# A decoder block on 8 cores: modulation rows summed in four column groups, one factor op, three more half-row buffers

**Profiler page.** One profiled execution on the slowest core, in us unless ns is written; L12 is line 12 of the kernel. 1 busy time (PEld: TensorE's weight loads), 2 busy tenths in 40 slices (PEclk: granted clock), 3 DMA queues, 4 the chain that ended last, 5 costly groups with the idle time before them and its releaser, 6 DMA issues.

```text
span 770.7 us, 8029 instructions; the slowest of 8 cores (758.6 to 770.7 us)
## 1 busy us (share of the span) xinstructions
PE 602.3 (78%) x2770; PEld 290.1 (38%) x2770; DVE 519.2 (67%) x1191; ACT 219.4 (28%) x544; POOL 257.4 (33%) x240
## 2 busy tenths in 40 slices
PE   3799998998889999788998656778783838386665
PEld 3745663454434444465644523334310102011111
DVE  5706677899938876688642393885977686864445
ACT  1317534323241201356512222312121222220002
POOL 0100172614410034488363204243352515264310
PEclk9579999999899999999999886797988978789999
DMA  8999785796639889677699998999999999999994
GB/s 255 320 338 330 237 228 210 223 299 222 189 132 338 307 274 334 226 254 247 199 313 341 325 342 286 298 329 337 335 341 344 329 337 342 341 338 332 331 359 182
DMA packets 36651, 224.32 MB, mean 291 GB/s; under 512 B 4673, under 2 KB 5057, under 8 KB 19201
## 3 DMA queue, kind: packets, MB, share of 16 engines
q0 software_dynamic: 27072, 153.63, 60.4%
q1 hardware_dynamic: 9536, 70.16, 26.9%
q10 hardware_dynamic: 2, 0.02, 0.0%
HBM read 223.27 MB, written 0.52 MB: 290 GB/s over the span
## 4 chain that ended last, share of the span: by engine, by line
PE 37%; DMA 36%; DVE 13%; issue 6%; ACT 4%; POOL 3%; SPq 1%; another core or an unknown queue 0%; DVEq 0%; POOLq 0%; ACTq 0%
DMA h_room<-in_experts,eid 14%; DMA ring<-in_experts,eid 10%; PE ps L570 5%; DMA pair_room<-in_w_ada_rest 5%; PE ps L1112 5%; PE ps L560 4%; PE ps L532 4%; PE ps L594 3%; DMA ring<-in_w_ada_cols 3%; DMA ada_room<-in_w_out 2%; PE ps L1002 2%; PE ps L1025 2%; POOL ada_row L2020 2%; DVE ring L1822 1%; PE ps L973 1%
## 5 line engine op out<-in xcount | busy, mean ns | idle before, releaser
L1112 PE MATMUL ps<-h_room 128*32 128x512 f32 x144 | 69.5, 704 | 55.2 <-DVE h_room L1968 55.2
L1112 PE MATMUL ps<-kv_room,h_room 128*32 128x512 f32 x108 | 55.7, 664 | 30.5 <-DVE h_room L1968 29.0
L2107 POOL DMA_INDIRECT h_room<-in_experts,eid x36 | 43.9, 1220 | 106.4 <-PE ps L1112 83.0
L2068 POOL DMA_INDIRECT ring<-in_experts,eid x36 | 38.4, 1065 | 94.7 <-DVE eid L1811 56.4
L1987 DVE CUSTOM_DVE_ANT_0 h_room<-h_room,ada_row 128x1024 f32<-128x1024 f32 x36 | 44.0, 1222 | 29.7 <-DMA h_room<-in_experts,eid 29.6
L1475 ACT ACTIVATE h_room<-h_room 128x1 f32<-128x1 f32 x96 | 18.5, 201 | 159.0 <-DVE h_room L1987 148.5
L2020 POOL TENSOR_TENSOR ada_row<-ada_row,pair_room 128x512 f32<-128x512 f32 x32 | 42.7, 1333 | 62.0 <-ACT pair_room L1214 60.6
L1112 PE MATMUL ps<-ring,h_room 128*32 128x512 f32 x132 | 54.0, 618 | 10.8 <-DVE h_room L1968 10.7
L560 PE MATMUL ps<-h_room,ring 128*128 128x512 f32 x128 | 59.3, 609 | 0.0
L570 PE MATMUL ps<-ring,h_room 128*128 128x512 f32 x128 | 56.5, 595 | 0.0
L2107 POOL DMA_INDIRECT kv_room<-in_experts,eid x27 | 31.7, 1173 | 67.9 <-PE ps L1112 52.1
(11 more groups left out here) (334 smaller groups left out, 1098.7 us busy)
## 6 DMA issues: line engine op xcount, KB each, us to landing
ada_room<-in_w_ada_rest POOLq DMA_DIRECT2D x8, 1024.0 KB, 7.5
pair_room<-in_w_ada_rest POOLq DMA_DIRECT2D x16, 512.0 KB
ada_room<-in_w_query SPq DMA_DIRECT2D x4, 2048.0 KB
ring<-in_w_ada_cols SPq DMA_DIRECT2D x3, 2048.0 KB, 19.7
ring<-in_w_gate SPq DMA_DIRECT2D x3, 2048.0 KB, 21.6
ring<-in_w_query SPq DMA_DIRECT2D x3, 2048.0 KB
h_room<-in_xT SPq DMA_DIRECT2D x16, 256.0 KB, 16.1
ring<-in_w_up SPq DMA_DIRECT2D x2, 2048.0 KB
```

What stands on the lines that cost most here:

```text
L1112: last = pe.matmul(ps[tokens, half, :], diag[j % DIAGS], rows[j % ROWBUFS][:, D + half * HALF:D + (half + 1) * HALF], start=(j < GROUPS), ...
L2068: pool.indirect_dma_start(early_rows[early_buffer(t)], None, half_rows, bass.IndirectOffsetOnAxis(ap=eid[:, NPICK - 2 * ETILES + t:NPICK - ...
L2107: pool.indirect_dma_start(rows[j % ROWBUFS], None, I["experts"], bass.IndirectOffsetOnAxis(ap=eid[:, j:j + 1], axis=0)).then_inc(sem(row_s ...
```

**Starting point.**

| what | us |
|---|---|
| time, median of 3 runs (range) | 771.08 (768.37 to 771.13) |
| the profiled execution, its own time | 772.5 |
| its span, slowest core (all cores) | 770.7 (758.6 to 770.7) |
| TensorE busy | 602.3 (78%) |
| VectorE busy | 519.2 (67%) |
| GpSimd busy | 257.4 (33%) |
| ScalarE busy | 219.4 (28%) |
| DMA, mean over the span | 291 GB/s, 224.32 MB |

**Reference program.**

```python
ada = silu(c) @ w_ada + b_ada                       # one row of 6 x 1024
shift1, scale1, gate1, shift2, scale2, gate2 = split(ada, 6)
h = rmsnorm(x, g_pre_mix) * (1 + scale1) + shift1
y = token_mixer(h)                                  # stick-breaking and top-256 attention, two gates, w_up, w_out
x = x + gate1 * rmsnorm(y, g_post_mix)
h = rmsnorm(x, g_pre_ffn) * (1 + scale2) + shift2
y = peer_ffn(h)                                     # w_query, keys, 8 heads x 16 experts of 16384, gathered rows
x = x + gate2 * rmsnorm(y, g_post_ffn)
```

**Change tried.**

- `sum_parts` puts the four modulation rows into four groups of 32 partitions (32 columns of the ones matrix each), all in two PSUM banks, in eight products that are issued once. `factor_parts` multiplies them all in one VectorE operation: (sum + 0 or 1) x gain or 1, from a `g_parts` tile with one gain row in each group.
- The result, `compact`, is spread to 128 partitions where it is used: `spread_part` for rows 0, 2, 1 and 3. Rows 0 and 3 are copied to SBUF by ScalarE, rows 2 and 1 are read from PSUM.
- The first up product of the early tokens stands ahead of the sums, and three times three `fill` steps around it instead of two behind.
- Three areas of `ada_row` serve as half-row buffers 21 to 23 of the early tokens' gathers; the first gathers cycle through nine buffers instead of six, and three more of the second half's gathers are issued during attention.
- The load of the fourth block of w_query is asked for after the first output product and no longer after the first scores.
- In `early_y` four of the products are moved behind the turn of h2.
- Several one-time semaphores are merged (not shown).

```diff
 NTILES = PH * HEAD_TILES
-FIRST_BUFS = 6
-LAST_FIRST_BUFS = (5, 0, 1, 2, 3)
-SECOND_BUFS = (19, 20, 6, 7, 8, 9, 12, 13, 18, 10, 11, 14, 15, 16, 17, 4, 0, 1, 2, 3, 6, 7, 8, 9, 12, 13, 10, 11, 14, 15, 16, 17)
-EARLY_IN_STEP = ((34, 35, 36, 17), (37, 38, 18, 19), (39, 40, 20, 21), (32, 22, 23, 24, 33), (25, 26, 27), (28, 29, 30), (31,))
-EARLY_AFTER = tuple(range(41, 64))
-EARLY_SIGNALS = tuple(f"row_in{b}" for b in range(16)) + ("g_rows_in", "ada_in0", "ada_in1", "ada_half_in0", "ada_half_in1")
+FIRST_BUFS = (0, 1, 2, 3, 4, 5, 21, 22, 23, 0, 1, 4, 2, 3, 5)
+CYCLE_BUFS = (0, 1, 2, 3, 5)
+EARLY_ROWS_ROOM = 6
+SECOND_BUFS = (19, 20, 6, 7, 8, 9, 12, 13, 18, 21, 22, 23, 10, 4, 11, 14, 15, 16, 17, 0, 1, 2, 3, 6, 7, 8, 9, 12, 13, 10, 11, 14)
+EARLY_IN_STEP = ((34, 35, 36, 17), (37, 38, 18, 19), (39, 40, 20, 21), (32, 22, 23, 24, 33), (25, 26, 27, 41), (28, 29, 30, 42), (31, 43))
+EARLY_AFTER = tuple(range(44, 64))
+EARLY_SIGNALS = tuple(f"row_in{b}" for b in range(16)) + ("g_rows_in", "ada_in0", "ada_in1", "ada_half_in0", "ada_half_in1",
+                                                        "row_in16", "row_in17", "row_in18")
 ROW_SIGNALS = ("row_in4", "ada_in1", "ada_half_in0") + tuple(f"row_in{b}" for b in (6, 7, 8, 9, 10, 0, 1, 2))
 EARLY_END = (56, 60, 64, 68)
+PART3_AT = 72
 
 ADA_RING = 3
...
     last_chunk = kv(8 * D, CHUNK)
     out_room = lambda k: kv((4 if k == 3 else 8 + k) * D, D)
...
+    h2_of = lambda g: ada_row[:, (0, 1, 3)[g - 1] * D:((0, 1, 3)[g - 1] + 1) * D]
+    compact = ada_row[:, 2 * D:3 * D]
+    part0_room, part3_room = kv(5 * D, D), kv(8 * D, D)
     own_group = lambda g: slice(g * EARLY, (g + 1) * EARLY)
...
-    g_rows = [kv((5 + n) * D, D) for n in range(3)]
+    g_parts = kv(5 * D, D + 1)
 
...
 
-        if t < 16:
-            return t % FIRST_BUFS
-        return LAST_FIRST_BUFS[(t - 16) % 5] if t < ETILES else SECOND_BUFS[t - ETILES]
+        if t < len(FIRST_BUFS):
+            return FIRST_BUFS[t]
+        return CYCLE_BUFS[(t - len(FIRST_BUFS)) % len(CYCLE_BUFS)] if t < ETILES else SECOND_BUFS[t - ETILES]
 
     last_use = lambda t: max([i for i in range(t) if early_buffer(i) == early_buffer(t)], default=None)
...
@@ -448,10 +455,10 @@
             load("q0", I["w_query"][0])
             sp.wait_ge(sem("early_dot_done"), ETILES)
             sp.dma_start(x_own, I["x_own"]).then_inc(sem("x_own_in"), 16)
+            sp.wait_ge(sem("out_first_done"), 1)
+            load("q3", I["w_query"][3])
             sp.wait_ge(sem("y_half_done"), 2)
             load("q1", I["w_query"][1])
-            sp.wait_ge(sem("s_done"), 2)
-            load("q3", I["w_query"][3])
             sp.wait_ge(sem("qp_done"), 3)
             load("q2", I["w_query"][2])
...
@@ -703,14 +710,21 @@
                                 skip_group_check=True)
                 last.then_inc(sem("early_pe"), 1)
 
-            def sum_parts(n, b):
-
-                if n >= 2:
-                    pe.wait_ge(sem("ada_halves_summed"), 1)
-                else:
-                    pe.wait_ge(sem("ada_summed"), DVE_PIECES)
+            def sum_parts():
+
+                pe.wait_ge(sem("ada_summed"), DVE_PIECES)
+                pe.wait_ge(sem("ada_halves_summed"), 1)
                 for half in range(2):
-                    last = pe.matmul(bank(b + half), consts["ones"], ada_row[:, n * D + half * HALF:n * D + (half + 1) * HALF],
+                    for n in range(4):
+                        last = pe.matmul(in_group(6 + half, n, 0, HALF), consts["ones"][:, 0:EARLY],
+                                         ada_row[:, n * D + half * HALF:n * D + (half + 1) * HALF], start=True, stop=True,
+                                         skip_group_check=True)
+                last.then_inc(sem("early_pe"), 1)
+
+            def spread_part(n, banks):
+
+                for half in range(2):
+                    last = pe.matmul(bank(banks[half]), consts["same"][own_group(n), :], in_halves(compact)[half][own_group(n), :],
                                      start=True, stop=True)
                 last.then_inc(sem("early_pe"), 1)
...
@@ -735,12 +749,11 @@
 
             def early_parts():
 
-                pe.wait_ge(*early_act("part1"))
-                pe.wait_ge(*early_dve("part3"))
+                pe.wait_ge(*early_dve("parts"))
                 for n in range(4):
                     for c in range(4):
-                        last = pe.matmul(in_group(n // 2, c, n % 2 * QUART, QUART), ident[0:EARLY, 0:EARLY], e_rows_of(ada_row, n, c),
-                                         start=(n % 2 == 0), stop=True, skip_group_check=True)
+                        last = pe.matmul(in_group((0, 1, 6, 7)[n], c, 0, QUART), ident[own_group(n), own_group(n)],
+                                         compact[own_group(n), c * QUART:(c + 1) * QUART], start=True, stop=True, skip_group_check=True)
                 last.then_inc(sem("early_pe"), 1)
 
...
             own("gate3", 0, "gate_done")
-            sum_parts(2, 6)
-            sum_parts(0, 4)
-            pe.wait_ge(*early_dve("part2"))
-            sum_parts(3, 6)
-            pe.wait_ge(*early_dve("part0"))
-            sum_parts(1, 4)
-            early_gates()
-            pe.wait_ge(sem("gate_kept"), 3)
-            early_up(0)
-            early_up(1)
-            pe.wait_ge(sem("gate_kept"), 4)
-            pe.wait_ge(sem("ksb_read"), 5)
-            early_parts()
             filled = [0]
 
...
 
-            fill(2)
+            pe.wait_ge(sem("gate_kept"), 3)
+            pe.wait_ge(*early_act("o"))
+            early_up(0)
+            fill(3)
+            sum_parts()
+            early_gates()
+            fill(3)
+            pe.wait_ge(sem("gate_kept"), 4)
+            pe.wait_ge(sem("ksb_read"), 5)
+            early_parts()
+            early_up(1)
+            fill(3)
             pe.wait_ge(*early_act("gates"))
             pe.wait_ge(*early_dve("merged"))
...
                 transpose4(6 + half, in_halves(t_sb)[half]).then_inc(sem("mergedT_done"), 1)
+            spread_part(0, (4, 5))
...
 
-            early_y(EARLY_Y_AT[0] + 1, EARLY_Y_AT[1])
+            spread_part(2, (6, 7))
+            early_y(EARLY_Y_AT[0] + 1, EARLY_Y_AT[0] + 5)
+            pe.wait_ge(sem("x1_ready"), 1)
+            spread_part(1, (2, 4))
+            early_y(EARLY_Y_AT[0] + 5, EARLY_Y_AT[1] - 4)
+
             for half in range(2):
                 pe.wait_ge(sem("h2_ready"), half + 1)
                 for k in range(4):
                     last = pe.transpose(ps[:, 6 + half, k * P:(k + 1) * P], h2[:, (4 * half + k) * P:(4 * half + k + 1) * P], ident)
                 last.then_inc(sem("h2T_done"), 1)
...
+                if j == PART3_AT:
+                    spread_part(3, (4, 5))
...
             load_act_set(nc, act, NATURAL_LOG_EXP)
-            act.wait_ge(*early_pe("part1"))
-            act.copy(ada_row[:, D:2 * D], two(4)).then_inc(sem("early_act"), 1)
             act.wait_ge(*early_pe("gates_turned"))
             act.copy(e_sig, bank(3)).then_inc(sem("early_act"), 1)
             act.wait_ge(*early_pe("parts_turned"))
-            act.copy(ix_room[:, 0:HALF], bank(0))
-            act.copy(ix_room[:, HALF:3 * QUART], ps[:, 1, 0:QUART])
-            act.copy(e_part3, ps[:, 1, QUART:HALF]).then_inc(sem("early_act"), 1)
+            act.copy(ix_room[:, 0:HALF].rearrange("p (b f) -> p b f", b=2), ps[:, 0:2, 0:QUART])
+            act.copy(ix_room[:, HALF:3 * QUART], ps[:, 6, 0:QUART])
+            act.copy(e_part3, ps[:, 7, 0:QUART]).then_inc(sem("early_act"), 1)
             act.wait_ge(*early_pe("merged_turned"))
             act.copy(e_mergedT, ps[:, 3, 0:QUART]).then_inc(sem("early_act"), 1)
...
                 act.copy(in_halves(mergedT)[half], bank(6 + half)).then_inc(sem("mergedT_ready"), 1)
+            act.wait_ge(*early_pe("part0"))
+            act.copy(part0_room, two(4)).then_inc(sem("early_act"), 1)
...
                     early_root(2, 2).then_inc(sem("early_act"), 1)
+                if j == PART3_AT + 3:
+                    act.wait_ge(*early_pe("part3"))
+                    act.copy(part3_room, two(4)).then_inc(sem("early_act"), 1)
...
 
-            def factor_row(n, b, g):
+            def factor_parts():
 
                 dve.wait_ge(sem("g_rows_in"), 16 * 3)
-                dve.wait_ge(*early_pe(f"part{n}"))
-                if n == 2:
-                    ins = dve.scalar_tensor_tensor(part_of(n), two(b), 1.0, g_rows[g], ALU.add, ALU.mult)
-                else:
-                    ins = dve.tensor_tensor(part_of(n), two(b), g_rows[g], ALU.mult)
-                ins.then_inc(sem("early_dve"), 1)
+                dve.wait_ge(*early_pe("parts_summed"))
+                dve.scalar_tensor_tensor(compact, two(6), g_parts[:, D:D + 1], g_parts[:, 0:D], ALU.add, ALU.mult).then_inc(
+                    sem("early_dve"), 1)
 
             best(6)
...
             best(8)
-            factor_row(2, 6, 1)
-            factor_row(0, 4, 0)
```

(75 more changed lines are left out.)

**Forecast.** TensorE was taken to bound the kernel behind GpSimd's last add into the modulation rows, DMA only much later. Gains of 10 to 11 and 4.5 us made 15, less 3 in reserve: 759 us, range 750 to 769.

**After the run.** Change in run time: -1.5%.

| | before | after |
|---|---|---|
| time, median (range), us | 770.34 (768.37 to 771.13), 4 runs | 757.17 (756.61 to 762.30), 4 runs |
| span of the profiled execution, by core, us | 758.6 to 770.7 | 748.4 to 754.9 |
| DMA, mean over the span | 291 GB/s, 224.32 MB | 296 GB/s, 223.14 MB |

The ratio is 0.9848, with a 95% interval of 0.9800 to 0.9895: 1.5% faster, 11.7 us of 770; the quotient of the two medians is a little lower, 0.983. In some executions of every kernel the cores of one die show a lower granted clock and take longer, so the ratios and intervals here are of executions without that, and experiments 1 to 4, which had none, are compared by cores 4 to 7 where these kept their clock (the median core of an execution, then the median execution).

A forecast was written before the change was run, and what follows sets the result against it.

The forecast's parts named there:

- The sums' cost: TensorE's modulation-row sums: eight grouped 32-column products take about 2 us instead of 8.83, so 7 us go.
- 10 to 11 us at the last value tile: TensorE's last value tile, at 313.8 us before, was to end 10 to 11 us earlier.
- 3 us of work moved into TensorE's idle time: First up product and six projection steps move; about 3 us of them fall into TensorE's idle time before the sums.
- 1 us of a shorter wait for w_out: The 14.78 us w_out wait gets shorter; as TensorE was busy with other products in it, only 1 us counted.
- VectorE should follow: VectorE's dots, ending near the last value tile, gain too: nine buffers instead of six shrink waits for rows (2.89 us once).
- for DMA not following at once: Reserve of 3 us taken off the 15 us total gain, in case DMA does not follow at once.
- The buffers, forecast 4.5 us: Three more half-row buffers let 1.5 MB be fetched before the DMA-bound part; at 337 GB/s that is 4.5 us.
- moves bytes, not time: The earlier load of the fourth query block was to move bytes only, with no gain in time.
- The way to a slower kernel that was named: Query load ahead of expert rows, and spreads, delay first routing; DMA idles: 776 us. Slower by over 0.5%: chance 0.06.
- The spreads: Four added spreads, some 7 us of TensorE, mostly during waits for rows; the one between x1 and h2 can cost 1 us.
- sum of 15 us: Total gain over the whole kernel before the 3 us reserve: 15 us less.

The follow-up runs named there:

- experiments 1 to 4: The changed kernel with old buffer plan (764.3 us), old TensorE order (763.8), sums issued five times (768.3), old query load (759.7); kernel before 769.8, cores 4 to 7.

**Why the prediction was right in its sum, and which steps missed.**

**The main cause.** The kernel took 757.17 us in place of 770.34, ratio 0.9848 (11.7 us of 770), for two reasons of about the same size, means of the eight cores. First, TensorE gets from the start of the modulation sums to the early tokens' query products in 33.9 us in place of 40.4: the sums in four column groups take 1.92 us in place of 8.83, and the new order of TensorE's work lets that time through. The routing of the early tokens, VectorE's dots and attention follow each other from there, so that the other tokens' first up product begins 6.1 us earlier. Second, from that product to the last early product the kernel waits for expert rows at 326 to 329 GB/s, and because three more half-row buffers let 1.5 MB be fetched before, this takes 75.7 us in place of 81.1. What lies behind the last early product, the expert stage above all, takes 305.9 and 305.2 us and moves 339 and 338 GB/s (core 3): it only begins earlier.

Each part was tested by itself. With the short sums and the new order, but the old buffers and query load, the kernel was 0.9909 (0.9877 to 0.9940) of the kernel before: 7.0 us. With the whole change, but the sum products issued five times over (8.79 us), it was 0.9943 (0.9923 to 0.9964): of 11.7 us 7.3 went by the point values, and the way to the query products took 40.9 us again. With the old buffer plan put back into the whole change the stretch to the last early product took 81.2 us again. On cores 4 to 7 of another chip the kernel before took 769.8 us, the change without the early query load 759.7, the change with TensorE's old order 763.8, with the old buffer plan 764.3, and with the sums five times over 768.3: each of the last three, which do have the early query load, lies 4 us or more above the second. How the 11.7 us divide between the two parts is known to 2 or 3 us only.

**The sums' cost.** Forecast: about 2 us, from grouped products of half the width; measured 1.92 us. So 6.9 us went, as forecast, but about 1.7 of them are the clock, which the forecast did not name: behind its idle time ahead of the sums TensorE ran at a granted clock of 0.50 for 3.4 us on six of the eight cores, and on core 6, without this dip, the old sums took 7.1 us. An ungrouped set of eight such products takes 6.87 us in this kernel's trace, so four groups side by side were 3.6 times as quick. The page "TensorE: Matmul & The Clock Gate" of the Trainium skill (section "Measured speedup vs the span model") has 2.38 times for three column tiles; four here agree with it in kind.

**10 to 11 us at the last value tile.** Measured 10.8 us. The forecast added 7 us of sums, 3 us of work moved into TensorE's idle time, and 1 us of a shorter wait for w_out. As a sum of busy time this is near: from the sums' start to the last value tile TensorE was busy 11.5 us less (mostly 6.7 us of sums, mean of the cores, and 4.8 us of work moved ahead of them), for which the sums began 1.0 us later. The wait for w_out ahead of the second early output product was 1.10 us before and is gone, but that for w_query grew from 0.20 to 1.95 us (core 3). As prices of the two parts it was mis-sized: with the short sums alone the way from the sums to the last value tile shrank by only 2.6 us, since TensorE waited up to 4.57 us for the second w_up load and about 1 us for the sigmoid (core 4), and the granted clock fell to 0.50 for 3.4 to 6.8 us near these waits on seven of the eight cores. The order was worth 7 us between the same points (94.7 to 87.7 us, two kernels on different chips).

**"VectorE should follow" failed.** Nine buffers in place of six were to shrink VectorE's waits for expert rows, so that the 10 to 11 us would go on behind the last value tile. VectorE's first dot came only 4.6 us earlier (287.3 to 282.7 us), since the early routing hangs on the early query products, which came 5.5 us earlier and not 11. The waits between the twelve dots did not shrink: 5.2 us before and 6.0 after, 5.2 with the old buffer plan put back. TensorE waited 6.9 us in place of 2.9 for VectorE at the start of attention (core 3). Of 10.8 us, 6.1 were left at the end of attention. The forecast took off 3 us "for DMA not following at once": the size of this reserve made up for most of the miss, and its reason was another one. That the forecast of 759 us came so near is in this part luck.

**The buffers, forecast 4.5 us.** The mechanism held. By the first up product of the other tokens, 6.1 us earlier, as many bytes had been moved as before (99.1 and 98.9 MB), though 1.2 MB less was to be moved in all; 24.9 MB in place of 26.4 were left up to the last early product, and that stretch was 5.4 us shorter. With the old buffer plan put back into the changed kernel the ratio was 0.9886 (0.9858 to 0.9915) where the changed kernel had 0.9848 (0.9800 to 0.9895): 2.9 us by the point values, and both nothing and 7 us lie at the edge of these intervals.

**The query load, "moves bytes, not time".** Two kernels that differ by it alone gave 0.9909 and 0.9886, 1.8 us for the early load, which the intervals do not tell from nothing. The way to a slower kernel that was named, that this load ahead of expert rows delays the first routing, did not happen in the mean: the routing's first query product came 5 us earlier (14 us on core 3), but 0.8 to 3.5 us later on three of the eight cores.

**The spreads.** Four spreads of 1.91 us, about 7 us of TensorE as forecast, were added. The forecast named 1 us for the one between x1 and h2, but its sum of 15 us (10 to 11 and 4.5) does not hold it. It was the wrong one: the one between x1 and h2 and its neighbour lie ahead of a wait of 28.23 us for expert rows (core 3), and the one that stands in the way, for 1.91 us, is that between the turn of the merged rows and the output product. No cost of it shows at the last early product either, which waits for rows.

By the kernels' times, in parts of 770 us, the terms are: sums and order 7.0, query load about 1.8, buffers 2.9. They add up to 11.7 because each is the step from one kernel to the next; the last one compares two chips. The forecast had 10 to 11 less 3, 0, and 4.5, together 12. What the order would be worth by itself, with sums that are not grouped, was not run.

**What to carry to other kernels.**

A product that is made shorter shows what it hid: here a weight load and a sigmoid, and six tenths of the time (4.3 of 6.9 us up to the last value tile) went to them as long as the work was not put in another order. TensorE paid for its idle time ahead of the sums twice, by the 3.11 us and by 3.4 us at half the clock behind it (core 3). Where a DMA-bound stage ends the kernel, ask when it can start and how many bytes are already there; time won ahead of it arrives only as far as the engine that asks for the rows comes earlier as well: of 10.8 us that TensorE had won at the last value tile, 6.1 came through. Look for the event that the next stage starts from, here the early tokens' query products, and not for the last product of the stage before. To measure such a cost inside a tuned kernel, issue the same work several times in its place.

**What the runs showed of the hardware.**

Eight products of 128 x 32 by 512 columns in float32, four column groups side by side, took 1.92 us once and 8.79 us five times over, 1.76 us a set: the groups overlap as well in a long stream as in a short one. Eight ungrouped ones take 6.87 us. Sixteen small products (32 x 32 by 256) that read from one group of partitions and write four column groups took 1.93 us; reading from four groups of partitions and writing four banks, they took 0.71 us. The granted clock fell to 0.50 for 3.4 us behind 2.2 to 3.1 us of idle TensorE on six of eight cores before the change; core 6, idle for 2.58 us, kept 1.0 (its eight ungrouped sums took 7.13 us, the others' 8.6 to 8.8 with the dip), and the changed kernel, without the idle time, kept it on all eight. The kernel before took 770.34 us in one set of executions and 783.44 us in another, with granted TensorE clocks of 0.92 and 0.90 on average over the cores.
